# Sample attention: two samples share one group of 32 array columns

### Which function is being tuned?

```python
def dsa_sample(q, k_new, v_new, qi, ki_new, wi, cache_k, cache_v, cache_idx_k, page_table):
    ...
    ki_past = cache_idx_k[page_table].reshape(DB, past, IDX_DIM)
    ki_all = jnp.concatenate([ki_past, ki_new.astype(ki_past.dtype)], axis=1)
    ...
    score = indexer_scores(qi, wi, ki_all, pos_q, pos_k)      # sum over 8 heads of w * relu(qi . ki)
    _, sel = lax.top_k(score, topk)                           # 256 of 2049 keys
    ...
    return attend_selected(q, ksel, vsel, valid).reshape(DB, DS, ATTN_WIDTH)
```

### What does the change do?

The 32 rows of a column group now hold two samples of 16 rows each: sample b4 in rows 0 to 15, sample 4 + b4 in rows 16 to 31. The stationary QB of each sample is zero in the other sample's 16 columns, and the two matmuls of a column group accumulate into the same bank. Scores, mask, maximum, exponential, scaling and turned probabilities are made for one sheet instead of two. The product with the values has 64 columns of each of the two samples as its moving operand, and the halves that mix samples are not read. The relu buffer alternates by key chunk instead of by sheet, and ScalarE does the relu ahead of the copy. The list of PSUM jobs is twelve shorter, and banks are numbered so that the job `pos` lies in bank 7. Cut to its core:

```diff
     b4, j = p // 32, p % 32
+    row_head, row_sample = j % 16, 4 * (j // 16) + b4
     ew = np.zeros((P, P))
     for h in range(8):
-        ew[64 + h, j == 8 + h] = 1
+        ew[64 + h, row_head == 8 + h] = 1
     c["head_of_row"] = ew
-    mb = np.zeros((P, 2, 8))
-    ws = np.zeros((P, 2, P))
-    eb = np.zeros((P, 2, P))
-    for s in range(2):
-        for q in range(P):
-            mb[q, s, 4 * s + b4[q]] = 1
-            if 8 <= j[q] < 16:
-                ws[q, s, p // 16 == 4 * s + b4[q]] = 1
-        for q in range(P):
-            if j[q] < 8:
-                eb[(4 * s + b4[q]) * 16, s, q] = BIG
+    mb = np.zeros((P, 8))
+    ws = np.zeros((P, P))
+    eb = np.zeros((P, P))
+    for q in range(P):
+        mb[q, row_sample[q]] = 1
+        if row_head[q] >= 8:
+            ws[q, p // 16 == row_sample[q]] = 1
+        else:
+            eb[row_sample[q] * 16, q] = BIG
     c["sample_of_row"] = mb
     c["score_rows"] = ws
     c["spread_rows"] = eb
...
-    js += [("sl", 0, 0), ("sl", 0, 1)] + [("kt", i) for i in range(16, 24)]
-    js += [("sl", 1, 0), ("sl", 1, 1), ("sc", 0)] + [("kt", i) for i in range(24, 32)]
-    js += [("sl", 2, 0), ("sl", 2, 1), ("sc", 1), ("sl", 3, 0), ("sl", 3, 1), ("sc", 2), ("sln",), ("sc", 3), ("scn",)]
+    js += [("sl", 0)] + [("kt", i) for i in range(16, 24)]
+    js += [("sl", 1), ("sc", 0)] + [("kt", i) for i in range(24, 32)]
+    js += [("sl", 2), ("sc", 1), ("sl", 3), ("sc", 2), ("sln",), ("sc", 3), ("scn",)]
...
-    js += [("mb", c, s) for c in range(4) for s in range(2)] + [("mbn",)]
+    js += [("mb", c) for c in range(4)] + [("mbn",)]
...
-    js += [("spT", s, g) for s in range(2) for g in range(4)] + [("spn",)]
+    js += [("spT", g) for g in range(4)] + [("spn",)]
...
-        LG = at(0, 2, NKEY)
-        XS = at(2 * NKEY, NKEY)
-        ZS = at(3 * NKEY, NKEY)
-        RL = at(3 * NKEY, 2, 512)
+        LG = at(0, NKEY)
+        XS = at(NKEY, NKEY)
+        ZS = at(2 * NKEY, NKEY)
+        RL = at(2 * NKEY, 2, 512)
         XSq = XS[:, 0:PAST].rearrange("p (g q t) -> p q g t", g=NPG, q=4)
-        LGq = LG[:, :, 0:PAST].rearrange("p s (g q t) -> p s q g t", g=NPG, q=4)
-        spT = at(2 * NKEY, 2, NPG, P)
+        LGq = LG[:, 0:PAST].rearrange("p (g q t) -> p q g t", g=NPG, q=4)
+        spT = at(NKEY, NPG, P)
         spo = at(0, 2, HD)
         w_o_sb = unit(8, KD, D)
 
...
+        def bank_of(n):
+
+            return (n - number[("pos",)] + 7) % 8
 
         def take(pe, *job):
 
             n = number[job]
             if n >= 8:
-                pe.wait_ge(S(f"drained{n % 8}"), n // 8)
-            return banks[n % 8]
+                pe.wait_ge(S(f"drained{bank_of(n)}"), n // 8)
+            return banks[bank_of(n)]
 
         def filled(*job):
...
+
+        WS = const("score_rows")
+
+        def by_sample(v, cols):
+
+            return v[:, 0:288].rearrange("p (s x) -> p s x", s=2)[:, :, 0:128].rearrange(
+                "p s (b j) -> p s b j", j=32)[:, :, :, cols]
...
                     wait_drained(pe, "kt", i)
+                b = take(pe, "sl", c)
                 for s in range(2):
-                    b = take(pe, "sl", c, s)
                     for b4 in range(4):
                         n = 4 * s + b4
                         keys = KT[c % 2][:, n * NPG:(n + 1) * NPG, :].rearrange("p g t -> p (g t)")
-                        ins = pe.matmul(b[32 * b4:32 * b4 + 32, :], QB[:, n, :], keys, start=True, stop=True,
+                        ins = pe.matmul(b[32 * b4:32 * b4 + 32, :], QB[:, n, :], keys, start=(s == 0), stop=(s == 1),
                                         skip_group_check=True)
-                    done(ins, "sl", c, s)
+                done(ins, "sl", c)
 
             def sample_score(c):
                 b = take(pe, "sc", c)
-                pe.wait_ge(S("ws_ready"), 2)
-                pe.wait_ge(S("relu_s"), 2 * c + 2)
-                for s in range(2):
-                    ins = pe.matmul(b[:, :], WS[:, s, :], RL[:, s, :], start=(s == 0), stop=(s == 1))
-                done(ins, "sc", c)
+                pe.wait_ge(S("ws_ready"), 1)
+                pe.wait_ge(S("relu_s"), c + 1)
+                done(pe.matmul(b[:, :], WS, RL[:, c % 2, :], start=True, stop=True), "sc", c)
 
             def turn_values(i):
                 b = take(pe, "vt", i)
...
             pe.wait_ge(S("spread_ready"), 1)
             for c in range(4):
-                for s in range(2):
-                    b = take(pe, "mb", c, s)
-                    done(pe.matmul(b[:, :], spread[:, s, :], drop[:, c * 512:(c + 1) * 512], start=True, stop=True),
-                         "mb", c, s)
+                b = take(pe, "mb", c)
+                done(pe.matmul(b[:, :], spread, drop[:, c * 512:(c + 1) * 512], start=True, stop=True), "mb", c)
             b = take(pe, "mbn")
-            for s in range(2):
-                ins = pe.matmul(b[:, s:s + 1], spread[:, s, :], drop[:, PAST:NKEY], start=True, stop=True)
-            done(ins, "mbn")
+            done(pe.matmul(b[:, 0:1], spread, drop[:, PAST:NKEY], start=True, stop=True), "mbn")
             for kt in range(2):
...
-            for s in range(2):
-                pe.wait_ge(S("prob_s_ready"), s + 1)
-                for g in range(4):
-                    b = take(pe, "spT", s, g)
-                    for i in range(4):
-                        ins = pe.transpose(b[:, i * P:(i + 1) * P], LG[:, s, (4 * g + i) * P:(4 * g + i + 1) * P], ident)
-                    done(ins, "spT", s, g)
+            pe.wait_ge(S("prob_s_ready"), 1)
+            for g in range(4):
+                b = take(pe, "spT", g)
+                for i in range(4):
+                    ins = pe.transpose(b[:, i * P:(i + 1) * P], LG[:, (4 * g + i) * P:(4 * g + i + 1) * P], ident)
+                done(ins, "spT", g)
             b = take(pe, "spn")
-            for s in range(2):
-                ins = pe.transpose(b[0:1, s * P:(s + 1) * P], LG[:, s, PAST:NKEY], ident)
-            done(ins, "spn")
+            done(pe.transpose(b[0:1, 0:P], LG[:, PAST:NKEY], ident), "spn")
             b = take(pe, "spv")
             for i in range(16):
                 wait_drained(pe, "vt", i)
-            for s in range(2):
-                for g in range(4):
-                    wait_drained(pe, "spT", s, g)
+            for g in range(4):
+                wait_drained(pe, "spT", g)
             wait_drained(pe, "spn")
             pe.wait_ge(S("vflat_in"), 16)
-            for s in range(2):
-                for pg in range(NPG):
-                    for b4 in range(4):
-                        n = 4 * s + b4
-                        pe.matmul(b[32 * b4:32 * b4 + 32, s * HD:(s + 1) * HD], spT[:, s, pg, 32 * b4:32 * b4 + 32],
-                                  V2[:, n * NPG + pg, :], start=(pg == 0), stop=False, skip_group_check=True)
+            values = V2.rearrange("p (s b g) d -> p s b g d", s=2, b=4)
+            newest = vflat[0:1, :].rearrange("p (s b d) -> p s b d", s=2, b=4)
+            for pg in range(NPG):
                 for b4 in range(4):
-                    n = 4 * s + b4
-                    ins = pe.matmul(b[32 * b4:32 * b4 + 32, s * HD:(s + 1) * HD], pnew[0:1, s, 32 * b4:32 * b4 + 32],
-                                    vflat[0:1, n * HD:(n + 1) * HD], start=False, stop=True, skip_group_check=True)
+                    pe.matmul(b[32 * b4:32 * b4 + 32, 0:2 * HD], spT[:, pg, 32 * b4:32 * b4 + 32], values[:, :, b4, pg, :],
+                              start=(pg == 0), stop=False, skip_group_check=True)
+            for b4 in range(4):
+                ins = pe.matmul(b[32 * b4:32 * b4 + 32, 0:2 * HD], pnew[0:1, 32 * b4:32 * b4 + 32], newest[:, :, b4, :],
+                                start=False, stop=True, skip_group_check=True)
             done(ins, "spv")
             pe.wait_ge(S("w_mv_in"), 16)
...
 
             def keep_logits(c):
-                for s in range(2):
-                    b = result(act, "sl", c, s)
-                    copy(LGq[:, s, c], b[:, :].rearrange("p (g t) -> p g t", g=NPG))
-                    if c >= 1 and s == 0:
-                        wait_filled(act, "sc", c - 1)
-                    act.activation(RL[:, s, :], b[:, :], ACT.Relu).then_inc(drained("sl", c, s), 1)
-                    wait_drained(act, "sl", c, s)
-                    act.sem_inc(S("relu_s"), 1)
+                b = result(act, "sl", c)
+                if c >= 2:
+                    wait_filled(act, "sc", c - 2)
+                act.activation(RL[:, c % 2, :], b[:, :], ACT.Relu).then_inc(S("relu_s"), 1)
+                copy(LGq[:, c], b[:, :].rearrange("p (g t) -> p g t", g=NPG), "sl", c)
...
                                ).then_inc(drained("pw", g), 1)
-            for s in range(2):
-                act.wait_ge(S("max_s"), s + 1)
-                act.activation(LG[:, s, :], LG[:, s, :], ACT.Exp, bias=stat[:, s:s + 1],
```

(118 more changed lines are left out.)

4 lines of the change are left out of this document (1 added, 3 removed).

### What does the profiler show before the change?

One profiled execution on the slowest core, in us unless ns is written; L12 is line 12 of the kernel. 1 busy time (PEld: TensorE's weight loads), 2 busy tenths in 40 slices (PEclk: granted clock), 3 DMA queues, 4 the chain that ended last, 5 costly groups with the idle time before them and its releaser, 6 DMA issues.

```text
span 1247.6 us, 15380 instructions
## 1 busy us (share of the span) xinstructions
PE 1168.1 (94%) x6037; PEld 519.2 (42%) x6037; DVE 386.7 (31%) x902; ACT 227.6 (18%) x452; POOL 53.0 (4%) x68
## 2 busy tenths in 40 slices
PE   7997788989999999999999999999999998999997
PEld 5774556776333333333333333333323232323332
DVE  2276980243323122222213222222213121212222
ACT  1245651144111101011111101011111101110102
POOL 2127100000000000000000000000000000000000
PEclk9998699999799999999999999999999999999999
DMA  9234256179799999999999999999999999999994
GB/s 374 91 135 176 79 198 232 48 297 427 293 405 428 427 427 427 428 426 428 427 428 427 428 427 427 426 428 427 427 428 428 427 428 427 428 428 428 428 427 201
DMA packets 44214, 452.07 MB, mean 362 GB/s; under 512 B 5484, under 2 KB 6408, under 8 KB 18023
## 3 DMA queue, kind: packets, MB, share of 16 engines
q1 hardware_dynamic: 41663, 437.08, 83.7%
q0 software_dynamic: 2480, 14.02, 3.0%
HBM read 448.70 MB, written 2.61 MB: 362 GB/s over the span
## 4 chain that ended last, share of the span: by engine, by line
PE 58%; DMA 24%; DVE 13%; ACT 2%; issue 2%; POOL 0%; SPq 0%; DVEq 0%; ACTq 0%
DMA mem<-in_w_up_dram 24%; PE psum L1229 19%; PE psum L1266 15%; PE psum L704 4%; PE psum L1216 3%; PE psum L1001 2%; DVE mem L2177 2%; PE psum L1180 2%; PE psum L909 2%; DVE mem L1932 2%; DVE mem L2169 1%; DVE mem L2172 1%; PE psum L1207 1%; ACT mem L1662 1%; DVE mem L2174 1%
## 5 line engine op out<-in xcount | busy, mean ns | idle before, releaser
L1229 PE MATMUL psum<-mem 128*64 128x512 f32 x2048 | 457.8, 597 | 14.1 <-DMA mem<-in_w_up_dram 14.1
L1229 PEld LDWEIGHTS psum<-mem 128*64 128x64 f32 x2048 | 142.9, 137 | 304.5 <-issue 274.3
L1266 PE MATMUL psum<-mem 128*64 128x512 f32 x1024 | 236.9, 600 | 0.0
L1266 PEld LDWEIGHTS psum<-mem 128*64 128x64 f32 x1024 | 66.6, 136 | 133.2 <-issue 112.6
L2169 DVE TENSOR_SCALAR mem<-psum 128x512 f32<-128x512 f32 x32 | 22.1, 692 | 276.0 <-PE psum L1229 276.0
L1662 ACT ACTIVATE mem<-mem 128x512 f32<-128x512 f32 x32 | 20.1, 629 | 468.1 <-DVE mem L2169 468.1
L1389 ACT ACTIVATE mem<-psum 128x512 f32<-128x512 f32 (+4 forms) x131 | 64.6, 544 | 128.6 <-PE psum L704 43.3
L2164 DVE TENSOR_TENSOR mem<-mem,psum 128x528 f32<-128x528 f32 x64 | 45.1, 704 | 130.3 <-PE psum L1216 130.3
L1216 PE MATMUL psum<-mem 128*128 128x264 f32 x256 | 65.5, 398 | 0.0
L2154 DVE TENSOR_SCALAR mem<-mem 128x64 f32<-128x64 f32 x99 | 25.0, 310 | 126.9 <-PE psum L1201 99.4
L1172 PE MATMUL psum<-mem 128*64 128x512 f32 x256 | 62.2, 607 | 0.0
(11 more groups left out here) (341 smaller groups left out, 899.2 us busy)
## 6 DMA issues: line engine op xcount, KB each, us to landing
mem<-in_w_up_dram SPq DMA_DIRECT2D x128, 2048.0 KB, 32.8
mem<-in_w_down_dram SPq DMA_DIRECT2D x64, 2048.0 KB, 34.6
mem<-in_w_in_dram SPq DMA_DIRECT2D x8, 868.0 KB, 14.6
mem<-in_w_o_dram SPq DMA_DIRECT2D x1, 4096.0 KB, 14.3
mem<-in_cache_mem_k_dram SPq DMA_DIRECT2D x1, 4096.0 KB, 14.8
mem<-in_cache_mem_v_dram SPq DMA_DIRECT2D x1, 4096.0 KB, 21.0
mem<-in_w_mk_dram SPq DMA_DIRECT2D x1, 2048.0 KB, 8.1
mem<-in_w_mv_dram SPq DMA_DIRECT2D x1, 2048.0 KB, 14.2
```

The lines of the kernel that those rows point to most:

```text
L1229: ins = pe.matmul(ps[64 * o:64 * o + 64, :], lhs, w[:, k % 2, g * 1024 + o * 512:g * 1024 + (o + 1) * 512], start=False, stop=(k == 7), sk ...
L1266: ins = pe.matmul(pso[64 * o:64 * o + 64, :], lhs, w[:, k % 4, o * 512:(o + 1) * 512], start=(k == 0), stop=(k == 7), skip_group_check=True)
```

### How long did it take before?

| | |
|---|---|
| time, median of 3 runs | 1252.46 us (1250.7 to 1255.07) |
| span of the profiled execution | 1247.6 us |
| PE busy | 1168.1 us (94%) |
| DVE busy | 386.7 us (31%) |
| ACT busy | 227.6 us (18%) |
| DMA moved | 452.07 MB, mean 362 GB/s |
| chain that ended last | PE 58%, DMA 24%, DVE 13%, ACT 2%, issue 2% |

### Did it help?

Run time stayed within half a per cent, down by 0.47%.

| | before | after |
|---|---|---|
| median of 17 runs each (us) | 1250.70 (1246.64 to 1255.07) | 1244.28 (1240.86 to 1249.71) |
| ratio, 95% interval | | 0.9953 [0.9941, 0.9966] |
| span of the profiled execution (us) | 1247.6 | 1240.8 |
| mean granted clock over the timed runs | 0.9787 | 0.9802 |

The ratio is a gain of 5.9 us, between 4.3 and 7.4. The clock of before is the mean of its runs in three of the comparisons.

A forecast was written before the change was run, and what follows sets the result against it. TensorE and VectorE alternate on the chain ahead of the experts, TensorE leading behind the rounds; then TensorE and the weight stream are nearly full. 0.8 + 0.95 + 0.6 + 2.1 + 0.3 + 4 = 8.75 us gave 1243.7 us, range 1239.5 to 1249.5.

The forecast's parts named there:

- the largest term: In the value product: TensorE's 3.48 us stall without an instruction goes, about 2 times in 3; 5.3 us, weighed 4.
- Ahead of the selection, 0.8 us: First count on TensorE stands behind turned values awaiting a DMA; gain capped at 0.6 us, 0.8 with an earlier gather.
- Half the mask's matmuls and the turns behind them, 1.55 us: Behind the rounds: half the mask's 1.90 us of matmuls saves 0.95; turns of the prompt's probabilities, waiting for banks, 0.6 less.
- Turning one sheet instead of two, 2.1 us: Turning the probabilities takes 3.66 us on TensorE; half of it saves 1.8, with 0.3 for the new key.
- The value product, for which 0.3 was taken: Product with the values streams as many columns as before in half the matmuls; 0.3 us saved.
- What is won ahead of the experts should reach the end whole: From 320 us TensorE and the weight stream are both nearly full, so gains between 90 and 205 us reach the end.
- The feared case: The stall stays and a second of the same price comes up elsewhere: 4.75 us won against 5.3 lost, 1253 us.

### Why the time came out near the forecast, and by other steps

The kernel became 5.9 us faster (4.3 to 7.4). The main cause, as far as the traces show it, is that scores, mask and probabilities are made for one sheet instead of two ahead of the prompt's output product. In two traces of each kernel the stretch from the gather of the values to the mask fell by 1.4 us in the mean, turning the probabilities with what follows it from 4.74 to 3.0 us in both traces, and the product with the values together with its wait by 0.65. That is 3.8 us of work and waits saved. The lead reaches the end through the weights of the experts: in every trace their first load is asked for 64.6 us behind the start of the output product, and once the loads have resumed after a pause at the router it is 918.6 to 919.7 us to the end.

How the 5.9 us divide isn't settled, because the clock moved both ways. Between the mask and the output product it took back what was won in those traces (37.07 us before, 36.94 after, by the means). In a third pair, with half of the router's transposes doubled in both kernels, it didn't: 37.83 before and 35.32 after, and 4.1 of the 4.8 us between the spans lay ahead of the output product. Behind the output product the changed kernel's traces met a higher clock at the router and the first expert (0.89 against 0.58), the pause of the weights was shorter (18.69 us in both traces against 22.42 and 21.61), and the same work took 3.95 us less. Whether that is the change's own doing isn't shown: each kernel repeated its form in its second trace, but two variants of the changed kernel had the long form of that part (1041.7 us with throwaway matmuls ahead of the mask, 1041.1 with the probabilities turned three times) and two the short one (1037.5 with two counts ahead of the values, 1037.6 with a weight load held back). In the third pair that part differs by 0.7 us, and those kernels are still about 5.5 us apart in time, with intervals of 0.2% on each side. Over the timed runs the mean granted clock of the two kernels differs by only 0.0015; at 0.45 us for each 0.001, the slope over the changed kernel's 17 runs, that is an estimate of 0.7 us of the 5.9, though a mean doesn't tell where in the run the clock was low.

The forecast was 1243.7 us and the measured median 1244.28. That it came so near is luck in part: the largest term, 4 us for a wait that should go, did not come, and 3.95 us arose behind the output product, where nothing was forecast.

- *Ahead of the selection, 0.8 us, since the first count stands behind values that come by DMA.* The mechanism holds and the term is too small. After the change TensorE waits 9.65 us for the values (3.98 before), and with the first two counts put ahead of them the second round of counting started 15.9 us behind the gather instead of 20.2. But of the old kernel the forecast had read one execution; in another the scores came last, and the count waited 2.18 us for VectorE. Measured 1.4 us in the mean, 0.4 to 2.4 from trace to trace.
- *Half the mask's matmuls and the turns behind them, 1.55 us.* This step failed in both traces of the changed kernel, since it left the clock out. From the mask to the next large product it took 8.81 us before and 8.90 and 10.30 after. The mask comes 11.4 to 11.9 us behind the start of the product ahead of it, before and after. In the changed kernel's traces that product took 8.05 and 7.10 us instead of 8.55 and 8.83, so TensorE stood idle longer, 3.81 and 4.52 us instead of 3.08 and 2.69, and behind that the granted clock was 0.50 where it had been 1.00. That isn't bound to the change: with a weight load held back that comes only later, the same program up to there took 8.58 us for the product, stood idle for 2.83, kept the full clock and took 7.56 us. With TensorE kept busy in that wait by throwaway matmuls the stretch took 7.55 us. So the work saved is worth 1.26 us at 2.4 GHz and nothing at 1.2.
- *Turning one sheet instead of two, 2.1 us.* Right; measured 1.74. The value product, for which 0.3 was taken, fell from 4.63 us without its wait to 4.37 and 4.60.
- *A wait of 3.48 us without an instruction, and the slow product behind it, would go with half the matmuls; weighed 4 us of the 8.75.* This step failed, and it was the largest. (Two chances in three of 5.3 us are 3.5, not 4; the sum would then be 8.3 us, and the forecast 1244.2.) The wait stayed at 3.02 and 2.67 us and the product behind it at 8.83 and 10.04. What sets it was read from one trace with a 2 MB weight load held back: the DMA share in the wait was 1.03 with it and 0.00 without, and the wait fell to 0.89 us, the next product to 7.13; the block of instructions moved inside the wait in the one kernel and ahead of it in the other. So the instructions stand behind the weights in the DMA engines. That fewer matmuls only reach the end of what has been fetched sooner is argued, not shown. The Trainium skill ("Runtime: NRT & Kernel Launch", section "Instruction fetch mechanics") says that each engine's instructions are refilled in blocks of 16 KiB while the current ones run, and that crossing a block's end is "mostly hidden". The trace agrees on the block (47 packets of 0.77 MB in all, 16.4 KB each) and not on the hiding: the wait was 3.02 us here, and the measurement decides.
- *What is won ahead of the experts should reach the end whole.* From the output product on this held in the traces up to the pause of the weights, which was 18.7 to 23.0 us long. With the weight load held back the output product started 4.2 and 6.2 us earlier than in the changed kernel's two traces, and the span was 4.3 and 6.2 us shorter; the times were about 2 us apart by the ratios (0.9921 beside 0.9937 on the same chip) and 3.3 by the medians. Ahead of the output product it failed for single stages: with the probabilities turned three times over, 3.5 us of additional work cost no time that was measured (1244.7 us; ratio to before 0.9951, against 0.9953 of the change itself). The wait for instructions was gone, and the product behind it ran at full clock.

The feared case, a second wait of that kind elsewhere, doesn't show between the mask and the output product.

### What carries over to other kernels?

Before a saving is counted, look at what the engine waits for next, since a wait takes up what is won or lost ahead of it: the wait for the values grew from 3.98 to 9.65 us when the scores came earlier, and 3.5 us of added transposes vanished in the wait for instructions. On TensorE the clock behind a wait belongs to the sum; here one saving was worth 1.26 us at full clock and nothing at half. A wait without an instruction, in a dense run of small matmuls while weights stream, was shortened here by moving a load, and not by halving the matmuls. One trace of each kernel isn't enough to place a gain of half a per cent: the old kernel's own two traces differ by 2.7 us ahead of the gather and by 1.8 in the selection.

### What did the runs show of the hardware?

- The granted clock fell from 1.00 (2.4 GHz) to 0.50 (1.2 GHz) behind idle times of TensorE of 3.8 to 4.5 us, and not behind ones of 3.1 and 2.7 us before the change, nor behind one of 2.8 us with a weight load held back. The 16 turns of the prompt's probabilities behind the mask took 3.22 and 3.65 us at the lower clock, and 1.94 with the load held back.
- It falls behind the wait for instructions too: the 16 matmuls of 512 columns took 8.83 and 10.04 us behind waits of 3.02 and 2.67 us, and 7.13 behind one of 0.89 or none. In the second trace of before it was 7.13 behind 3.21 us, so the wait's length alone doesn't decide it.
- The product of 32 columns and 128 moved columns takes 3.70 us for 128 matmuls. With those of the new key, and without its wait, the product with the values took 4.37 us at full clock, and 4.63 with twice the matmuls of half the width.
- A wait of TensorE without an instruction can be a block of instructions on its way: in the changed kernel one packet of the instruction queue moved inside the 3.02 us, beside weights that filled the DMA engines (share 1.03).
- Over the 17 runs of the changed kernel the time fell by 0.45 us for each 0.001 of mean granted clock (correlation -0.81).
